# Units seven to twelve of the first projection multiplied in two parts in place of whole

**Trace summary.** The page is one execution under the profiler, slowest core; times in us unless marked ns, Lnnn a source line. Parts: engine busy times, 40 slices in busy tenths (PEclk is TensorE's granted clock), DMA queues, the critical chain, the costliest instruction groups (busy, mean ns, idle before and its releaser), DMA issues.

```text
span 2262.4 us, 29953 instructions
## 1 busy us (share of the span) xinstructions
PE 2248.0 (99%) x12278; PEld 2073.7 (92%) x12278; DVE 1346.5 (60%) x1959; ACT 1002.8 (44%) x1408; POOL 37.9 (2%) x83
## 2 busy tenths in 40 slices
PE   9999999999999999999999999999999999999998
PEld 6779998979999988999898899989899998899987
DVE  3778966698444677743467855357784534443343
ACT  3455466454344544353544525354443435433332
POOL 0000000000000000000000000000000000000000
PEclk9999999999999999999999999999999999999999
DMA  9764654454443533544343353435335434444332
GB/s 380 298 217 145 241 199 142 172 173 162 168 158 123 184 131 122 182 148 155 128 179 131 122 214 121 150 130 179 129 122 178 130 125 154 156 152 158 122 131 93
DMA packets 102461, 367.91 MB, mean 163 GB/s; under 512 B 12339, under 2 KB 14515, under 8 KB 101812
## 3 DMA queue, kind: packets, MB, share of 16 engines
q1 hardware_dynamic: 102326, 366.00, 45.5%
HBM read 347.02 MB, written 18.93 MB: 162 GB/s over the span
## 4 chain that ended last, share of the span: by engine, by line
PE 92%; DVE 4%; issue 0%; ACT 0%; DVEq 0%; ACTq 0%
PE ps L614 91%; DVE wlo L1330 1%; DVE pr L1482 1%; PE ps L684 1%; PE ps L644 0%; DVE g_lo L1383 0%; DVE early L1482 0%; DVE h_lo L1376 0%; ACT h_f L1016 0%; DVE pr L1504 0%; DVE h_wait L1360 0%; DVE h_wait L1362 0%; DVE xt L1400 0%; DVE gate L1350 0%; ACT junk L996 0%
## 5 line engine op out<-in xcount | busy, mean ns | idle before, releaser
L1330 DVE TENSOR_TENSOR wlo<-raw,whi 128x1024 fp32r<-128x1024 f32 x531 | 647.3, 1222 | 521.4 <-ACT whi L948 520.0
L614 PE MATMUL ps<-h_hi,whi 128*128 128x384 f32 (+1 forms) x2808 | 924.9, 329 | 1.1 <-ACT h_f L1016 0.8
L948 ACT ACTIVATE whi<-raw 128x1024 fp32r<-128x1024 f32 x531 | 561.2, 1058 | 821.5 <-DMA raw<-in_w_gu 538.9
L614 PE MATMUL ps<-h_hi,wlo 128*128 128x384 f32 (+1 forms) x2808 | 919.4, 327 | 0.0
L614 PE MATMUL ps<-h_lo,whi 128*128 128x384 f32 (+1 forms) x2808 | 919.3, 327 | 0.0
L614 PEld LDWEIGHTS ps<-h_hi,whi 128*128 128x128 f32 x2808 | 528.7, 188 | 6.6 <-issue 3.6
L614 PEld LDWEIGHTS ps<-h_lo,whi 128*128 128x128 f32 x2808 | 528.7, 188 | 2.5 <-issue 0.7
L614 PEld LDWEIGHTS ps<-h_hi,wlo 128*128 128x128 f32 x2808 | 528.6, 188 | 0.0
L614 PE MATMUL ps<-whi,g_hi 128*128 128x512 f32 x748 | 235.0, 395 | 1.7 <-issue 0.9
L614 PE MATMUL ps<-whi,g_lo 128*128 128x512 f32 x748 | 231.1, 390 | 0.0
L614 PE MATMUL ps<-wlo,g_hi 128*128 128x512 f32 x748 | 230.9, 390 | 0.0
(11 more groups left out here) (144 smaller groups left out, 1315.3 us busy)
## 6 DMA issues: line engine op xcount, KB each, us to landing
raw<-in_w_gu SPq DMA_DIRECT2D x264, 512.0 KB, 3.2
raw<-in_w_mix SPq DMA_DIRECT2D x150, 512.0 KB, 3.2
raw<-in_w_dn SPq DMA_DIRECT2D x132, 512.0 KB, 3.2
xr<-in_x_all SPq DMA_DIRECT2D x29, 512.0 KB, 6.0
xr<-x_all SPq DMA_DIRECT2D x17, 512.0 KB, 5.7
pre<-in_w_ada SPq DMA_DIRECT2D x16, 512.0 KB, 10.5
x_all<-xr SPq DMA_DIRECT2D x5, 1536.0 KB, 7.5
xr<-in_w_ada SPq DMA_DIRECT2D x12, 512.0 KB, 7.8
```

What stands on the lines that cost most here:

```text
L614: return nc.tensor.matmul(out, lhsT, rhs, start=start, stop=stop, skip_group_check=True)
L948: nc.scalar.activation(whi[:, s, :], raw[:, s, :], ACT.Copy).then_inc(w_hi, 1)
L1330: tt(wlo[:, s, :], raw[:, s, :], whi[:, s, :].bitcast(F32), ALU.subtract).then_inc(w_lo, 1)
```

**Timings so far.**

| what | before |
|---|---|
| median of three runs | 2264.22 us |
| profiled execution: its time / its span | 2264.21 / 2262.4 us |
| TensorE busy | 2248.0 us (99%) |
| VectorE busy | 1346.5 us (60%) |
| ScalarE busy | 1002.8 us (44%) |
| DMA, 24 to 100 us | 27.09 MB, mean 357 GB/s |

**Reference program.**

```python
h = _rmsnorm(x, g_pre_mix) * (1 + sc1) + sh1
proj = h @ w_in                         # float32: 1024 x 2176, 17 units of 128 output columns
xa, xb, xc = ...                        # columns for pooling, convolution module, short convolution
mix = concatenate([pool(xa), conv(xb), short_conv(xc)]) @ w_out
x = x + gt1 * _rmsnorm(mix, g_post_mix)
h = _rmsnorm(x, g_pre_ffn) * (1 + sc2) + sh2
x = x + gt2 * _rmsnorm((silu(h @ w_gate) * (h @ w_up)) @ w_down, g_post_ffn)
```

**Patch.**

`PARTS1`, the first unit that is whole again, goes from 6 to 12. Units 7 to 12 of the first block are thereby split by ScalarE and VectorE and multiplied by `project` (24 matmuls) in place of `project_whole` (8 float32 matmuls).

```diff
-PARTS0, PARTS1 = 4, RING
+PARTS0, PARTS1 = 4, 2 * RING
 
 def whole(n):
     return n < PARTS0 or PARTS1 <= n < NIN
```

**After the run.** New time over old: 1.0025, so close to no change.

| what | before | after |
|---|---|---|
| median of 11 runs | 2264.2 us | 2269.19 us (2267.49 to 2271.46) |
| ratio, 95% interval | | 1.0025 (1.0017 to 1.0034) |
| profiled execution: its time / its span | 2264.21 / 2262.4 us | 2268.89 / 2267.1 us |
| TensorE busy | 2248.0 us | 2247.1 us |

What follows compares the result with a forecast made beforehand. TensorE, 99% busy, was taken to bound the kernel. Shorter units give -2.9 us and new waits for evacuations +7.4, sum +4.5 us, so 2268.8 us, range 2264.0 to 2275.0; slower by over 0.2% had chance 0.50.

Steps and rivals of the forecast that it cites:

- its mechanism: Units 7 to 12: ScalarE's splits wait for late loads ahead of evacuations TensorE needs, adding 7.4 us of new waits.
- four waits of 2.0, 1.4, 2.0 and 2.0 us: TensorE waits for evacuations before the conditioning step and units 7, 8 and 10: 7.4 us in all.
- the landings: Late loads in the first block: units 9, 10 and 12 land at 53.9, 58.9 and 66.9 us.
- the wait before unit 10: TensorE needs unit 8 evacuated at 66.3 us, but it is evacuated at 68.3: a wait of 2.0 us.
- if the pauses also lower the granted clock, it is more: TensorE's new pauses may lower its clock, putting the time above 2268.8 us; no size given.
- The gain: Units 7 to 12 on TensorE: 2.97 us in two parts against 3.45 whole, six times 0.48, 2.9 us saved.
- VectorE's six subtractions: On VectorE, they keep ahead of TensorE and partly fill its later idle time; counted as nothing.
- The other side: Loads land some microseconds earlier relative to TensorE, waits vanish, shorter units leave 2261.3 us; faster by over 0.2% given 0.07.
- what moves the end of unit 12 moves the end of the kernel: From 52 to 75 us TensorE runs whole units back to back, so any shift there reaches the kernel's end.

**Why the prediction was right, and where its terms were off.**

The change made the kernel 5.0 us slower, 2264.2 to 2269.19 us; the forecast was 4.5 us, 2268.8 us, and its mechanism is the main cause: ScalarE splits a unit of weights four places ahead (rounds unit n + 4 to its high part) just ahead of evacuating unit n (copying its result out of PSUM), the split waits for a load that lands late, and TensorE waits for the evacuation. With this alone put into the old kernel, a copy by ScalarE that nobody reads and the matmuls as they were, the time rose by 5.1 us, to 2269.73 (the old kernel took 2264.63 beside it). With the splits of the changed kernel moved behind the evacuations and everything else kept, it fell to 2264.11.

- The forecast said that four waits of 2.0, 1.4, 2.0 and 2.0 us arise, before a step of the conditioning matrix, which stands between units, and before units 7, 8 and 10. They came at these four places and measured 1.71, 2.07, 1.90 and 0.48, 6.2 in place of 7.4.
- The forecast read the landings from the trace before, 53.9, 58.9 and 66.9 us for units 9, 10 and 12. They were 54.2, 59.3 and 67.3. Loads issued behind others landed 8 to 14 us after their issue, while some 420 GB/s were moved. When the loads of units 9 to 12 were put ahead of eleven others of 512 KB each, unit 12 landed at 58.05 us, and the waits before units 7, 8 and 10 went. The Trainium skill, "DMA: Bandwidth & Descriptors", section "Queues, rings and completion order", says that each DMA engine takes its ring's descriptors in order; by that rule what is queued ahead makes a load late, and the trace agrees.
- The mis-sized term is the wait before unit 10, forecast at 2.0 and measured at 0.48. What was missing was the clock: after three pauses of about 2 us it was granted at 0.52 while unit 8 ran, which took 1.5 us longer. This was forecast to come on top of the sum ("if the pauses also lower the granted clock, it is more"), and that step failed: TensorE had to wait for the landing of unit 12 in any case, so the slow clock used up time that would have been waiting. 0.48 + 1.5 is the forecast 2.0. That this exchange left the sum almost as it was, the forecast had not reasoned out; to that extent its closeness is luck.
- The gain was put at 6 x 0.48 = 2.9 us, from one unit in two parts at 2.97 us. Units that follow each other without a pause take 2.88, which was measured with the splits behind the evacuations and the loads first, 0.57 less than a whole one. In the changed kernel, with a restart after each pause, the six take 18.1 us of 55.63 to 79.43 (less 1.86 for a conditioning step, 2.38 of waits, 1.5 of slow clock), 3.0 each: 20.7 - 18.1 = 2.6 us in all.
- So 6.2 + 1.5 - 2.6 = 5.1 us is what arises, and it stays to the end: unit 13 is evacuated 5.0 us later than before, counted from the first evacuation (83.08 - 42.12 against 78.30 - 42.37), and the kernel ends 5.0 us later.
- VectorE's six subtractions were counted as nothing. In the changed kernel that held, no wait for a low part stands there. It does not hold once the waits are gone: with the splits moved behind the evacuations, units 10 and 12 waited 1.7 us for low parts, and behind the projection ScalarE waited 3.4 us for VectorE, and TensorE 0.69 us for ScalarE.
- The other side, that the waits vanish and 2261.3 us are left, did not come, and was not reached even with the waits taken away: with splits behind the evacuations and loads first it was 2263.97 us, the same as before within its interval of 0.9988 to 1.0006.
- The forecast took it that what moves the end of unit 12 moves the end of the kernel. For the delay this held. For a gain it did not show: with the splits behind the evacuations and the loads first, unit 12 ended about 3.2 us earlier than in the old kernel, counted from the first evacuation (71.92 - 42.94 against an estimated 67.63 + 2 x 3.45 - 42.37, where 67.63 is the start of unit 11), and 0.7 us of that were left at the end, not clear of the noise.

**What to carry to other kernels.**

An operation that is given to an engine with spare time is not free if the engine runs it ahead of something that the bound engine needs: look at what the new operation waits for, and read that time from the trace, not its length alone. A load that lands late but unnoticed before the change is the number to look for. Then ask what the gain would meet once the wait is repaired; here the six shorter units gave 3.4 us, the next load took 1.6 of it, a later wait that goes back to VectorE probably a part, and what was left did not show clear of the noise.

**What the runs showed of the hardware.**

Pauses of about 2 us did not always lower the clock. In the changed kernel the granted clock was 1.00 after TensorE's pauses of 1.71 and 2.07 us and fell to 0.52 for most of unit 8, after a third of 1.90 us; in the run where ScalarE only made copies that nobody reads, pauses of 2.00, 1.89, 1.29 and 0.77 us left it at 1.00 (windows view of that run, from the end of the second pause on; the stretch from 48 to 56 us is at 1.00 too):

```profile
56.00:72.00 16.00, 13.61 (x61) 11.36 (x62) 15.97 (x43) 4.45 (x9) 0.00 (x0) 1.00 0.94 366
```

The Trainium skill, "TensorE: Matmul & The Clock Gate", Part 1, says that the throttled state is the default and activity releases it. The trace of the changed kernel agrees: it is 1.00 again from 64.90 to 68.10 us, with unit 9. The run with the copies shows that pauses of this length need not bring the low clock back; what decided between the two runs was not tested.
